# Other row capacities per class of experts: 276 units in 69 steps instead of 264 in 66, in a new order

**Profiler page.** How to read it: one execution, slowest core, us unless ns; L and a number is a source line. 1 busy time by engine, 2 the same in 40 slices (tenths; PEclk the granted TensorE clock), 3 DMA queues, 4 the chain that set the end, 5 groups by cost and what they waited for, 6 DMA issues and landing times.

```text
span 1136.2 us, 23708 instructions
## 1 busy us (share of the span) xinstructions
PE 1011.0 (89%) x9215; PEld 614.3 (54%) x9215; DVE 465.9 (41%) x1174; ACT 358.1 (32%) x874; POOL 363.8 (32%) x453
## 2 busy tenths in 40 slices
PE   3899997889988997789989989999999999999674
PEld 1698896556775454444544545555555555555310
DVE  5427893046204646624543464332222222232233
ACT  4433432234324547731113222222222222222211
POOL 2233334322241024233112444443444434434100
PEclk9899999899988996789979999999999999999899
DMA  9422225555218000022018699999999989998697
GB/s 358 161 78 81 81 78 189 196 196 186 96 59 316 1 1 1 1 57 85 37 34 344 252 341 343 379 411 389 348 355 411 353 298 344 394 354 279 202 410 295
DMA packets 79807, 249.83 MB, mean 220 GB/s; under 512 B 24442, under 2 KB 24558, under 8 KB 77262
## 3 DMA queue, kind: packets, MB, share of 16 engines
q1 hardware_dynamic: 49184, 181.25, 43.3%
q0 software_dynamic: 30512, 67.07, 16.2%
HBM read 307.79 MB, written 44.27 MB: 310 GB/s over the span
## 4 chain that ended last, share of the span: by engine, by line
PE 77%; DMA 11%; DVE 3%; ACT 3%; issue 3%; POOL 2%; SPq 0%; DVEq 0%; POOLq 0%; ACTq 0%
PE bank L2088 20%; PE bank L2106 11%; PE bank L2070 5%; PE bank L1573 5%; PE bank L1574 5%; PE bank L1575 5%; PE bank L1896 4%; DMA pairs<-pair_dram 4%; PE bank L1679 2%; DMA ada_third<-in_w_ada 2%; PE bank L1601 2%; DMA w_stage<-in_w_in 2%; PE bank L1990 2%; DMA w_stage<-in_w_ada 2%; PE bank L1824 2%
## 5 line engine op out<-in xcount | busy, mean ns | idle before, releaser
L2088 PE MATMUL bank<-slot,xt 128*32 128x256 f32 x4224 | 242.0, 381 | 14.9 <-issue 13.2
L2088 PEld LDWEIGHTS bank<-slot,xt 128*32 128x32 f32 x4224 | 141.7, 110 | 130.7 <-issue 56.4
L1573 PE MATMUL bank<-h_hi,w_hi 128*128 128x288 f32 x464 | 142.3, 307 | 0.0
L1574 PE MATMUL bank<-h_lo,w_hi 128*128 128x288 f32 x464 | 139.1, 300 | 0.0
L1575 PE MATMUL bank<-h_hi,w_lo 128*128 128x288 f32 x464 | 138.8, 299 | 0.0
L2106 PE MATMUL bank<-slot,hid_t 128*32 128x512 f32 x1056 | 127.0, 598 | 0.7 <-ACT hid_t L1538 0.7
L1205 POOL DMA_INDIRECT slot<-in_w_moe,idx_w x60 | 61.5, 1026 | 144.8 <-DVE out_rows L2587 46.6
L789 POOL TENSOR_TENSOR w_lo<-w_stage,w_hi 128x1024 fp32r<-128x1024 f32 x28 | 67.1, 2395 | 106.8 <-ACT w_hi L1269 106.8
L1532 ACT ACTIVATE sg<-bank 128x128 f32<-128x128 f32 x66 | 18.3, 278 | 258.4 <-PE bank L2088 258.4
L1573 PEld LDWEIGHTS bank<-h_hi,w_hi 128*128 128x128 f32 x464 | 89.8, 194 | 12.2 <-issue 11.8
L2581 DVE TENSOR_TENSOR hid<-sg,bank 128x128 f32<-128x128 f32 x66 | 19.0, 287 | 185.4 <-issue 138.9
(11 more groups left out here) (397 smaller groups left out, 1482.5 us busy)
## 6 DMA issues: line engine op xcount, KB each, us to landing
slot<-in_w_moe SPq DMA_DIRECT2D x192, 512.0 KB, 7.3
w_stage<-in_w_ada SPq DMA_DIRECT2D x32, 512.0 KB, 5.2
pairs<-pair_dram SPq DMA_DIRECT2D x16, 1024.0 KB, 10.5
w_stage<-in_w_in SPq DMA_DIRECT2D x29, 512.0 KB, 3.6
resid<-in_w_ada SPq DMA_DIRECT2D x2, 2048.0 KB, 13.4
w_out_sb<-in_w_out SPq DMA_DIRECT2D x1, 4096.0 KB, 14.4
o_t<-in_x_t SPq DMA_DIRECT2D x4, 576.0 KB, 5.6
feat<-in_w_ada SPq DMA_DIRECT2D x1, 2048.0 KB, 17.8
```

What stands on the lines that cost most here:

```text
L1573: mm(out, hi_w, hi_x, start=first, stop=False)
L1574: mm(out, hi_w, lo_x, start=False, stop=False)
L2088: ins = mm(bank[2 + i % 2][r, 0:2 * P], xt[:, i % 2, k, r], slot_of(place_no)[:, 2 * P * k:2 * P * (k + 1)], start=(k == 0), stop=(k == KD ...
```

**Starting point.**

| | us |
|---|---|
| median of 3 executions | 1140.03 (1134.94 to 1140.99) |
| the profiled execution | 1137.94 |
| span in its profile | 1136.2 |
| TensorE busy | 1011.0 (89%) |
| VectorE busy | 465.9 (41%) |
| GpSimd busy | 363.8 (32%) |
| ScalarE busy | 358.1 (32%) |

**Computes.**

```python
s = jax.nn.sigmoid((t @ w_router[l]).astype(jnp.float32))
_, sel = lax.top_k(s + b_router[l].astype(jnp.float32), TOP_K)
...
a = jnp.einsum('nd,edf->nef', t, w_e_gate[l, es])     # d = 1024, f = 128
u = jnp.einsum('nd,edf->nef', t, w_e_up[l, es])
hid = jax.nn.silu(a) * u * gates[:, es, None]
out = out + jnp.einsum('nef,efd->nd', hid, w_e_down[l, es])
```

**Change tried.** The capacities of the 16 classes change: one unit more in classes 2, 3, 4 and 10, one less in classes 0 and 7. A quarter has 53 instead of 51 units of ranked experts and 16 instead of 15 places beyond. The order of places in a quarter is another one, slots 8 and 9 may be used up to the last step, and one table lies at another address.

```diff
-CAPACITY = (13, 9, 4, 3, 3, 3, 3, 3, 2, 2, 1, 1, 1, 1, 1, 1)
-BEYOND, N_OVER = 1, 60
+CAPACITY = (12, 9, 5, 4, 4, 3, 3, 2, 2, 2, 2, 1, 1, 1, 1, 1)
+BEYOND, N_OVER = 1, 64
...
-BLOCK = (("rank", 6), ("over", 4), ("rank", 12), ("over", 3), ("over", 13), ("rank", 0), ("over", 1), ("rank", 11),
-         ("over", 0), ("rank", 10), ("over", 2), ("rank", 13), ("rank", 1), ("over", 7), ("rank", 15), ("over", 8),
-         ("over", 9), ("rank", 3), ("rank", 7), ("over", 12), ("rank", 9), ("rank", 14), ("over", 11), ("over", 6),
-         ("rank", 2), ("over", 14), ("rank", 5), ("over", 5), ("rank", 8), ("over", 10), ("rank", 4))
+BLOCK = (("rank", 3), ("over", 5), ("rank", 9), ("over", 14), ("rank", 6), ("over", 13), ("rank", 0), ("over", 0),
+         ("over", 11), ("over", 15), ("rank", 11), ("rank", 5), ("rank", 4), ("rank", 15), ("over", 3), ("over", 6),
+         ("rank", 10), ("over", 10), ("rank", 1), ("over", 2), ("over", 7), ("rank", 13), ("over", 8), ("rank", 7),
+         ("over", 4), ("rank", 2), ("over", 9), ("rank", 12), ("rank", 8), ("rank", 14), ("over", 1), ("over", 12))
...
-SLOT_END = {7: N_STEPS - 3, 8: N_STEPS - 5, 9: N_STEPS - 5}
+SLOT_END = {7: N_STEPS - 3}
...
-        strict = at("strict", [P, NT], after("row_of"), BF16, 2)
-        assert places["strict"][1] <= places["xt"][1]
+        strict = at("strict", [P, NT], after("idx_w"), BF16, 2)
+        assert places["row_of"][1] <= places["xt"][1]
```

**Forecast.** The prediction took the expert stage to be bound by TensorE: three steps more, +19.3 us, less 6 us of pauses given back, sum +13 us, so 1153 us, range 1145 to 1161.

**After the run.** New time over old: 1.0071, so slower.

| | before | after |
|---|---|---|
| median, 10 executions each, us | 1134.93 (1130.84 to 1140.99) | 1145.51 (1136.96 to 1150.83) |
| ratio to before, 95% interval | 1 | 1.0071 (1.0047 to 1.0095) |
| profiled execution, us | 1137.94 | 1144.81 |
| span in its profile, us | 1136.2 | 1143.1 |
| first gate and up matmul to last down matmul, us | 444.05 | 453.72 |

The change makes the kernel slower by 0.7%, about 8 us (5 to 11). The two medians of ten lie 10.6 us apart, at the upper end of that interval. Two of the three executions shown ahead of the prediction, and so their median of 1140.03 us, lay at the upper end of what the kernel before takes.

The account below looks back on a forecast made before the run.

Parts of the forecast that it names:

- the give-back: In the expert stage, idle time of TensorE that comes back as larger capacities drop weight loads: 6 of 15 us.
- The three steps: In the expert stage, 12 added units make three TensorE steps of 6.44 us, 19.3 us, all on the chain.
- The reading of the pauses: In the expert stage, TensorE's 13.2 us of waits in nine pauses without a shown releaser are late weights.
- The way to no change at all: Expert stage: new order with fewer weight loads removes every pause, about 4 us left, 1144 us; within 0.5%: 0.11.

**Why the prediction was right in direction and too high in size.**

The prediction was 13 us slower: three steps more at 6.44 us, 19.3 us, less 6 us of TensorE's pauses in the expert stage. Measured were about 8 us (5 to 11) in the ratio, and 9.7 us in the profiled stage (here and below: from the first gate and up matmul of the expert steps to the end of the last down matmul, one profile of each kernel). The step that failed is the give-back: it was put at 6 us and came to 9.6 in the stage, and the cause that it was worked out from, late weights, was not the cause of the pauses.

The predicted time of 1153 us was also counted from 1140.03 us, the median of three executions. Ten gave 1134.93, so 5.1 of the 7.5 us between 1153 and the measured 1145.51 come from the starting point and not from the sum. That 1145.51 lies just inside the predicted range, 1145 to 1161, says little for the sum.

**The three steps: right.** The main cause of the slowdown is the 12 units more, three steps of 6.44 us of TensorE each, computed though there are no more tokens than before. With the three steps taken out of the changed kernel again, its stage was 438.62 instead of 453.72 us and its ratio to the kernel before 0.9961 (0.9935 to 0.9988) instead of 1.0071 (1.0047 to 1.0095). With the loads of empty places left out of either kernel, the stages were 429.37 us for 66 steps (2.0 us of waits remaining) and 446.25 us for 69. With the new capacities in the old order the stage of 69 steps was 463.35 us, against 444.05 for the 66 steps before: 19.3 us, the size of the term. That it agrees to a tenth is luck, since the pauses happen to cost the same in both; the ratio there, 1.0138 (1.0079 to 1.0198), is about 16 us.

**The pauses given back: too small a term.** The prediction gave back 6 of 15 us, 13.2 of waits and 2 of matmuls that are longer behind them; the stage grew by 9.7 us instead of 19.3, so 9.6 came back, of the 17.1 us that the pauses cost before. Waits fell from 13.2 to 5.9 us, which is 7.3; the rest is for the most part matmuls that are longer behind a pause. The largest of these in the kernel before, in the chain of waits:

```profile
926.09 2.10 issue
928.19 5.35 PE bank L2088 x64
```

and a stretch of the same kernel within it:

```profile
929.00:932.00 3.00, 3.00 (x40) 1.95 (x32) 0.00 (x0) 0.00 (x0) 1.02 (x1) 0.55 0.95 273
```

The third column from the end is TensorE's granted clock: 0.55, most of it at 1.2 instead of 2.4 GHz, after a pause of 2.10 us. The step's gate and up matmuls took 5.35 instead of 3.66 us. The prediction had all matmuls behind a pause at 3.66 us. The changed kernel has no step as long as this one.

**The reading of the pauses: wrong.** The prediction took the waits without a shown releaser for late weights, and drew its 6 us from the weights that larger capacities would spare. They did spare 22 MB, all 14 loads of weights for places beyond, the units that take what is past an expert's capacity (not about 19, as the prediction read off 67 MB: with none of them filled the software queue still moves 45.06 MB). But with these 14 loads moving nothing in the kernel before, 9.6 of 13.2 us of waits stayed and the stage lost 2.3 us. With the loads of empty places left out instead, and all the megabytes still moved, the waits of the kernel before fell to 2.0 us, and those of the changed kernel to none. So nearly all pauses end on loads that move nothing: an empty place beyond still issues an indirect load, TensorE still waits for it, and where its slot came free only three steps earlier, it can come too late. In the changed kernel such a load was issued at 696.09 us, and TensorE, done with all else at 701.81, went on at 703.02, with the DMA engines at a share of 1.04. In a stretch with a share of 0.68, a load issued 5.6 us ahead of its step came in time.

The Trainium skill, in "DMA: Bandwidth & Descriptors", section "Anatomy of one DMA — SWDGE (gpsimd) path", gives such a transfer about 2 us and its bytes over 436 GB/s; an estimate from it for a load of no bytes is about 2 us. The measured 6.9 us from issue to the matmul that waited, 1.0 us of it the issue on GpSimd, is far above that; the measurement decides, and it was made on engines at a share of 1.04.

**What gave the time back: mostly the order.** With the changed capacities and the old order the pauses cost 17.1 us, as much as before the change, though the 22 MB were gone; with the new order 7.5 us. In ratios that is 1.0138 (1.0079 to 1.0198) against 1.0071 (1.0047 to 1.0095), whose intervals just overlap. Fewer bytes by themselves gave 2.3 us, in the kernel before with its 14 loads moving nothing. With 14 loads of the same size put back into the new order the pauses cost 14.5 us, but about 5.9 of the 7.1 us more lie at one step, where a load put back had only three steps of time, which none of the filled places had before the change. So how much of the 9.6 us needed the fewer bytes besides the order stays open.

Why this order has fewer late loads is only partly shown: it has 14 places beyond that begin three steps after their slot's last use, the kernel before has 13, so the number of close ones is not the reason. Of the 13 steps of the changed kernel with such a place five paused; in the 8 us ahead of them the DMA engines' share was 0.88 to 1.04, ahead of the others 0.59 to 0.89. That full engines make the load late is argued from these shares; how the order keeps the engines emptier at these steps was not tried by itself.

**The way to no change at all** that the prediction named, every pause gone, was not reached by the change but by leaving its empty loads out: 0.9991 (0.9959 to 1.0024) in time and 2.2 us over in the stage, where the prediction had put about 4 us over.

**What to carry to other kernels.**

A wait for which the profile names no engine need not be a wait for bytes: look at which transfer the next work needs, when it was issued and whether it moves anything at all. Work of fixed shape that stands in for a possible case costs its full time when the case doesn't come, in compute and in transfers: price steps by the undisturbed step, and look at empty transfers on their own. Where a schedule is tuned and its sizes are changed at once, run the new sizes in the old order; here that showed 19.3 us of cost and 9.6 us of gain in a stage that grew by 9.7 us.

**What the runs showed of the hardware that was not expected.**

An indirect load whose indices are all out of bounds is not free: it took 1.0 us of GpSimd, 144 packets of the software queue, and, in the changed kernel at 696.09 us, 6.9 us from issue until the waiting matmul ran. Leaving 43 of them out took 14.7 us off the stage of the kernel before.

A pause of TensorE can cost more than its length, and its length alone does not tell whether it does: after the wait of 2.10 us the granted clock was 0.55 for 3 us and the step's matmuls took 5.35 us, while after the wait of 2.35 us (step 8 before) they took 3.66 us.
